# A two-layer decoder trunk: the next tile's input projections ahead of the top-k, and expert retrieval as one stream over the units

## The chip, the cores and the metric

The kernel runs on one core of a Trainium2 chip. The metric is the time of one execution on the device in microseconds (us), as the median of several runs. TensorE is PE in the profile (PEld is its weight load), VectorE is DVE, ScalarE is ACT, GpSimd is POOL and SyncE is SP. Each engine works through its own instruction list in order and waits on semaphores for the others. All numbers are fp32.

## The reference, cut to what matters

Two layers are applied to 512 prompt tokens and to 8 x 4 decode tokens. Per layer:

```
h   = rmsnorm(x, norm1_g) * (1 + sc1) + sh1
mix = concat(gated_deltanet(h @ w_in), sliding_window_attention(h @ w_in)) @ w_out
x   = x + g1 * mix
h2  = rmsnorm(x, norm2_g) * (1 + sc2) + sh2
q   = h2 @ peer_wq                              # 8 heads, 2 halves of 128
s1, i1 = top_k(q_half0 . keys0, 16);  s2, i2 = top_k(q_half1 . keys1, 16)
top_s, pos = top_k(s1[:, None] + s2[None, :], 16);  eidx = i1[..] * 128 + i2[..]
a   = gelu(h2 . peer_u[eidx]) * softmax(top_s)  # 128 experts of each token
x   = x + g2 * sum_k a_k * peer_v[eidx_k]
```

`sc`, `sh` and `g` come from a product of the conditioning vector with `w_ada` ("modulation"), and a final rmsnorm closes the trunk. The retrieval reads one row of 4 KB of `peer_u` and one of `peer_v` for each of 128 experts of each token.

## The kernel before, in words

A unit is one tile of 128 token rows: four prompt tiles and one batch tile (the decode tokens, spread over 128 rows) per layer, so ten units, u = 0 to 9; u = 4 and u = 9 are the batch tiles. A unit has a dense part (`dense`) and a retrieval (`peer`), each written once for each engine as a generator.

The dense part goes through named seams. `norm1`; `conv0` to `conv2`, `swq`, `z`, `misc` are the input projections (PE L1177, L1184, L1189, L1191), called the head below. Then come the convolution, the DeltaNet with seven levels of a triangular inverse (`half`/`level`), attention, the output projection (`wo`), `norm2`, the query projections `wq0` to `wq3` and the product with the keys (`keys`, L1341): the body. Last is the top-k on DVE: `halves` picks the best 16 of 128 for each half, `pairs` the best 16 of 256 sums and their indices, and the gates are closed at L1063. `pairs(0)` stands ahead of the end of the query projections, `pairs(1)` to `pairs(3)`, `halves(3)` and the gates behind it. Weights stream through two slots of 2 MB (`W`, L380, in the order of `CHUNKS`), each refilled when the projection that read it is done.

The retrieval of a unit goes in rounds of two experts: 64 rounds for a prompt tile and 16 for a batch tile, whose 32 tokens are spread over all 128 rows by a trip through DRAM (L413 to L424, "the bounce"). A round is: POOL issues two gathers of `peer_u` and two of `peer_v` of 128 rows of 4 KB (L521, L528); DVE multiplies the `u` rows with h2 and sums (L1092); ACT takes gelu (L716); DVE multiplies with the gate (L1083); ACT makes a diagonal matrix (L709); PE multiplies it with the `v` rows and adds into two PSUM banks `ACC` (L1360). There are four buffers for each of `u` and `v`, and PE is two rounds behind DVE (`LAG`).

`both` and the table `SEAMS` lay the two parts into one order: behind each seam of unit u's dense part stand so many rounds of unit u-1's retrieval. In front of a unit, whatever is left of the last unit's retrieval is drained: PE closes `ACC` (L1374), DVE adds the result to the residual (L1100, L1103), and only then comes the next `norm1` (L800 to L807). DVE copies h2, gates and indices aside at that point (L504, L1076, L1077). Unit 0 has no retrieval beside it (the modulation of layer 1 is put in), unit 5 has the 16 rounds of unit 4's, the others 64; the 16 rounds of unit 9 stand alone at the end, and then the final norm. Units 1 to 3 and 6 to 8 are hardware loops.

## Time and profile before

| | |
|---|---|
| median of 3 runs | 4621.32 us (4618.36 to 4634.27) |
| the profiled execution, its own time | 4632.76 us |
| its span | 4630.9 us |
| busy: PE / DVE / POOL / ACT | 3714.2 / 2710.7 / 2334.0 / 991.5 us |
| moved by DMA | 1533.01 MB, mean 331 GB/s |
| mean granted PE clock | 0.905 |

The profile is one execution. A wait is shown as the idle time of an engine and what released it. The busy time of PE is that of overlapping matmuls, taken once.

### The profile page before, as it was taken

The page shows a single profiled execution, that of the slowest core. Times are in us where ns is not written, and L with a number is a line of the kernel's source. Part 1 is how long each engine was busy: PE and PEld are TensorE (multiplying, and loading weights), DVE is VectorE, ACT ScalarE, POOL GpSimd, SP SyncE. Part 2 cuts the span into 40 slices and gives each one's busy share as a digit, 9 for nine tenths or more (in the row PEclk, how much of TensorE's full clock was granted, in tenths as well). Part 3 has the DMA queues.
Part 4 walks back from the last instruction along what each step waited for, and adds up shares of the span by engine and source line. Part 5 has one row for each costly group of instructions (what it writes and reads, how often), then busy time and mean ns, then how long its engine had stood idle before and what let it go on. Part 6 is the DMA issues. An engine that isn't in the chain of part 4 may idle for free.

```text
span 4630.9 us, 49238 instructions
## 1 busy us (share of the span) xinstructions
PE 3714.2 (80%) x15260; PEld 2196.5 (47%) x15260; DVE 2710.7 (59%) x6327; ACT 991.5 (21%) x2447; POOL 2334.0 (50%) x2216
## 2 busy tenths in 40 slices
PE   7776989698879878988657498869887987898765
PEld 1444545354545444565244455535454544556521
DVE  0226665766567675653735656566666667565374
ACT  0111322132113212321112132113211321232111
POOL 0000675567457755653414167547745775565354
PEclk9888999899989998988879799989998998998988
DMA  7625999899989999979656499989998999997977
GB/s 270 246 80 204 412 397 403 303 409 374 403 317 399 387 332 388 364 288 323 248 222 266 180 399 393 402 309 391 381 377 337 400 375 331 386 364 290 328 260 307
DMA packets 362980, 1533.01 MB, mean 331 GB/s; under 512 B 44760, under 2 KB 46680, under 8 KB 340832
## 3 DMA queue, kind: packets, MB, share of 16 engines
q0 software_dynamic: 313344, 1140.99, 64.8%
q1 hardware_dynamic: 43152, 331.63, 18.6%
q10 hardware_dynamic: 6192, 56.91, 3.3%
q8 instruction: 134, 2.20, 0.2%
q14 instruction: 158, 1.29, 0.1%
HBM read 1509.12 MB, written 24.89 MB: 331 GB/s over the span
## 4 chain that ended last, share of the span: by engine, by line
PE 43%; DVE 21%; DMA 19%; issue 9%; POOL 3%; ACT 3%; SPq 1%; DVEq 0%; POOLq 0%; ACTq 0%
PE ACC L1360 18%; DMA ubuf<-in_peer_u,idxp 6%; DVE ubuf L1092 5%; PE B L1177 5%; DMA W<-in_w_big 4%; DMA vbuf<-in_peer_v,idxp 3%; PE B L1334 3%; PE ACC L1136 3%; PE B L1321 2%; DMA W<-dram_mod 2%; POOL ubuf L521 2%; PE B L1146 2%; POOL vbuf L528 2%; DMA vbuf<-in_peer_v,idxb 2%; PE B L1184 1%
## 5 line engine op out<-in xcount | busy, mean ns | idle before, releaser
L1360 PE MATMUL ACC<-vbuf,diag 128*128 128x512 f32 x4352 | 2069.4, 623 | 412.3 <-ACT diag L709 314.9
L1360 PEld LDWEIGHTS ACC<-vbuf,diag 128*128 128x128 f32 x4352 | 831.2, 200 | 1456.7 <-issue 919.6
L521 POOL DMA_INDIRECT ubuf<-in_peer_u,idxp x1024 | 1110.8, 1085 | 705.6 <-DVE a L1092 306.5
L528 POOL DMA_INDIRECT vbuf<-in_peer_v,idxp x1024 | 1081.5, 1056 | 705.4 <-PE ACC L1360 430.6
L1092 DVE CUSTOM_DVE_ANT_0 ubuf<-ubuf,h2p 128x1024 f32<-128x1024 f32 x1088 | 1295.5, 1223 | 192.2 <-DMA ubuf<-in_peer_u,idxp 148.7
L709 ACT ACTIVATE diag<-ident,a 128x128 f32<-128x128 f32 x1024 | 355.3, 395 | 1235.1 <-DVE a L1083 1187.4
L1177 PE MATMUL B<-hT,W 128*128 128x128 f32 x2560 | 300.7, 280 | 37.9 <-DMA W<-in_w_big 36.5
L1177 PEld LDWEIGHTS B<-hT,W 128*128 128x128 f32 x2560 | 298.4, 196 | 55.7 <-DMA W<-in_w_big 42.5
L1334 PEld LDWEIGHTS B<-hT,W 128*128 128x128 f32 x2560 | 295.3, 194 | 23.3 <-issue 19.7
L1334 PE MATMUL B<-hT,W 128*128 128x128 f32 x2560 | 297.3, 278 | 5.2 <-DMA W<-in_w_big 3.7
L716 ACT ACTIVATE a<-a 128x2 f32<-128x2 f32 x544 | 110.3, 203 | 853.0 <-DVE a L1092 852.6
L504 POOL COPY idxp<-idx 128x64 uint32<-128x64 uint32 x8 | 4.1, 510 | 490.3 <-DVE gate L1063 481.2
L1083 DVE TENSOR_TENSOR a<-a,gatep 128x2 f32<-128x2 f32 x544 | 86.9, 160 | 224.2 <-ACT a L716 215.3
L905 DVE TENSOR_TENSOR uT<-uT,B 128x512 f32<-128x512 f32 x70 | 48.1, 688 | 241.6 <-PE B L1229 241.6
L1321 PE MATMUL B<-W,hT 128*128 128x512 f32 x320 | 140.0, 595 | 7.3 <-ACT hT L678 7.3
L1136 PE MATMUL ACC<-ubuf,small 128*9 128x512 f32 x256 | 116.2, 612 | 34.2 <-DMA ubuf<-in_w_ada 34.2
L832 DVE TENSOR_TENSOR qkvT<-uT,cw 128x1536 f32<-128x1536 f32 x10 | 17.6, 1758 | 195.7 <-ACT uT L574 161.5
L1146 PE MATMUL B<-ident,h 128*128 128x128 f32 x80 | 19.6, 426 | 136.7 <-DVE h L807 136.7
L1228 PE MATMUL B<-U,uT 128*128 128x128 f32 x560 | 116.1, 291 | 4.7 <-ACT U L643 4.7
L980 DVE TENSOR_TENSOR h<-B,W 128x512 f32<-128x512 f32 x20 | 12.9, 686 | 177.4 <-DMA W<-dram_mod 146.5
L1229 PE MATMUL B<-uT,U 128*128 128x128 f32 x560 | 115.0, 289 | 0.0
L993 DVE MAX8 v<-J 128x8 f32<-128x128 f32 x160 | 34.9, 280 | 134.5 <-ACT J L692 134.2
(252 smaller groups left out, 3766.6 us busy)
## 6 DMA issues: line engine op xcount, KB each, us to landing
W<-in_w_big SPq DMA_DIRECT2D x110, 2048.0 KB, 11.0
ubuf<-in_w_ada ACTq DMA_DIRECT2D x16, 2048.0 KB, 8.1
vbuf<-in_w_ada ACTq DMA_DIRECT2D x8, 2048.0 KB, 8.0
ubuf<-in_peer_u,idxp POOLq DMA_INDIRECT x1024, 6.8
vbuf<-in_peer_v,idxp POOLq DMA_INDIRECT x1024, 6.9
W<-dram_mod SPq DMA_DIRECT2D x10, 1536.0 KB
W<-in_w_misc SPq DMA_DIRECT2D x10, 1056.0 KB, 7.9
W<-dram_mod SPq DMA_DIRECT2D x10, 1024.0 KB
```

The costliest lines, as they stand in the source:

```text
L521: g.indirect_dma_start(out=ubuf[:, e // G % R, e % G, :], out_offset=None, in_=ins["peer_u"], in_offset=off).then_inc(u_in[e % SLOTS_UV], 16)
L528: g.indirect_dma_start(out=vbuf[:, v // G % R, v % G, :], out_offset=None, in_=ins["peer_v"], in_offset=off).then_inc(v_in[v % SLOTS_UV], 16)
L709: last = A.activation(diag[:, k % R, j, :], pick[:], ACT.Copy, scale=a4[:, k % R, 2, j:j + 1])
L1092: last = V.tensor_tensor_reduce(row, row, h2p[:], 1.0, 0.0, ALU.mult, ALU.add, a4[:, k % R, 0, j:j + 1])
L1136: last = T.matmul(ACC[n % 2][0:9, :], cT3[:, k, :], w[:, k, :], start=(k == 0), stop=(k == KC - 1))
L1146: last = T.transpose(bank[:, P * j:P * j + P], src(4 * i + j), ident[:])
L1177: last = T.matmul(B[2 + i][:, P * j:P * j + P], blocks(c)[:, j, k, :], hT[:, k, :], start=(k == 0), stop=(k == KC - 1))
L1228: T.matmul(B[2][:, P * hh:P * hh + P], XT[:, hh, :], U1[:, hh, :], start=True, stop=True)
L1229: last = T.matmul(B[3][:, P * hh:P * hh + P], U1[:, hh, :], XT[:, hh, :], start=True, stop=True)
L1321: last = T.matmul(B[i][:], hT[:, k, :], cols(f"wo{i}")[:, k, :], start=(k == 0), stop=(k == KC - 1))
L1334: last = T.matmul(B[(4, 5, 0, 1)[i]][:, P * j:P * j + P], blocks(f"wq{i}")[:, j, k, :], hT[:, k, :], start=(k == 0), stop=(k == KC - 1))
L1360: last = T.matmul(ACC[c][:], diag[:, k % R, j, :], vbuf[:, k % R, j, 512 * c:512 * c + 512], start=False, stop=False, skip_group_check=True)
```

## The change

The dense part of every engine is split in three: `head(u)` (norm1 and the input projections), `body(u)` and `tail(u)` (the top-k from `pairs(0)` on). `program` runs, for each u, `body(u)` and then `head(u + 1)` and `tail(u)` seam by seam side by side. SP's list has no seams any more.

The retrieval is one list of 544 rounds (`ROUNDS`) that is not cut at units. `DUE` says how many rounds are done by the end of each u: none beside unit 0, 54 beside each of units 1 to 4, 48 beside unit 5, 64 beside each of units 6 to 9, and 24 after the last. `due` spreads them over the seams by the shares of `BODY` and `JOINT`. The result of unit u-1 is added to the residual inside round 2 of unit u (`finish`), and POOL instead of SP loads what it needs for that (`LOAD_AT`). h2, gates and indices each have two homes by the parity of the unit (h2 of unit 5 is in a third), and the copies aside are gone. The zero matmuls that opened and closed `ACC` are gone; the first and last matmul of a unit carry the flags. All loops are unrolled. The first units read their input where it lies, without the copy of L297. The final norm of three tiles lies among the last rounds, that of the last two in `finish`.

```
+LOAD_AT = 10
+DUES = L * UNITS
...
-SEAMS = dict(norm1=1, conv0=1, conv1=1, conv2=1, swq=1, z=2, misc=2, qkv=2, qk=2, decay=2, kk=2,
-             **{f"{at}{i}": 1 for i in range(LEVELS) for at in ("half", "level")},
-             ks=1, rhs=1, sup0=0, sup1=0, sup2=0, sup3=0, state=2, scores=2, softmax=3, pv=2, wo=2, norm2=1,
-             wq0=1, wq1=2, wq2=3, wq3=3, keys=2, top0=2, top1=2, top2=1, top3=3)
...
+HEAD = ["norm1", "conv0", "conv1", "conv2", "hswq", "hz", "hmisc"]
...
+BODY = dict(swq=2, z=2, misc=2, qkv=2, qk=3, decay=2, kk=2,
+            **{f"{at}{i}": 1 for i in range(LEVELS) for at in ("half", "level")},
+            ks=1, rhs=2, sup0=0, sup1=0, sup2=0, sup3=0, state=2, scores=3, softmax=3, pv=2, wo=3, norm2=1,
+            wq0=1, wq1=1, wq2=2, wq3=2, keys=1)
+JOINT = dict(zip(HEAD, (2, 2, 1, 2, 1, 2, 1)))
...
+DUE = [0, 54, 108, 162, 216, 264, 328, 392, 456, 520]
+ROUNDS = [(u, k) for u in range(L * UNITS) for k in range(SG if u % UNITS == TILES else PG)]
+RESET_AT = DUE[TILES] - R
...
+def due(u):
+
+    share = BATCH_SHARE if u % UNITS == TILES else SHARE
+    steps, lo, passed = {}, DUE[u - 1], 0
+    for seam, n in share.items():
+        passed += n
+        hi = DUE[u - 1] + (DUE[u] - DUE[u - 1]) * passed // PG
+        steps[seam] = range(lo, hi)
+        lo = hi
+    return steps

...
-        h2 = hz[:, 0:D]
...
-        h2p, g2p, xp = sb("h2p", [P, D]), sb("g2p", [P, D]), sb("xp", [P, D])
+        h2p, g2p, xp = sb("h2p", [P, 2, D]), sb("g2p", [P, D]), sb("xp", [P, D])
...
-        gate, gatep = sb("gate", [P, EXPERTS]), sb("gatep", [P, EXPERTS])
-        idx, idxp = sb("idx", [P, EXPERTS], U32), sb("idxp", [P, EXPERTS], U32)
-        idxb = sb("idxb", [P, EXPERTS // 4], U32)
+        gates = sb("gates", [P, 2, EXPERTS])
+        idxs = sb("idxs", [P, 2, EXPERTS], U32)
...
+        h2s = [hz[:, 0:D] if u == UNITS else h2p[:, u % 2, :] for u in range(DUES)]
...
-            def both(kind, layer, tile, other, table):
-                seams = []
-                for seam in dense(kind, layer, tile, layer * UNITS + tile):
-                    seams.append(seam)
-                    for _ in range(table.get(seam, 0)):
-                        next(other, None)
-                assert seams == list(SEAMS), seams
-                for _ in other:
-                    pass
...
+            for u in range(DUES):
...
+                def meet(seam):
+                    for i in table.get(seam, ()):
+                        step(i)
+                    if u == 0:
+                        for _ in range(MOD_SEAMS.get(seam, 0)):
+                            next(spare, None)
+
...
+                for seam in body(u):
+                    seams.append(seam)
+                    meet(seam)
+                assert seams == list(BODY), seams
+                ahead = head(u + 1) if u + 1 < DUES else iter(HEAD)
+                end = tail(u)
+                for seam in HEAD:
+                    assert next(ahead) == seam
+                    assert next(end) == seam
+                    meet(seam)
+                assert next(ahead, None) is None and next(end, None) is None
...
-            sp.dma_start(outs["xbuf"][0], ins["xs"]).then_inc(x0_in, 16)
...
-            sp.wait_ge(x0_in, 16)
...
+                    if c == "wo0" and layer and tile == 0:
+                        bounce(u - 1)
+                    if c == "mod_b" and batch:
+                        keep_cache(u)
...
-                wait("x_stored", 0)
...
-                sp.dma_start(xp[:], outs["xbuf"][layer + 1, tile]).then_inc(s["xp_in"], 16)
-                sp.dma_start(g2p[:], mod_rows(layer, kind == "batch", 5 * D, D)).then_inc(s["xp_in"], 16)
-                yield
...
+            for e in range(len(ROUNDS) * G + AHEAD_U):
...
+                        if k == LOAD_AT:
...
+                            g.dma_start(xp[:], outs["xbuf"][layer + 1, tile]).then_inc(s["xp_in"], 16)
+                            g.dma_start(g2p[:], mod_rows(layer, batch, 5 * D, D)).then_inc(s["xp_in"], 16)
...
-                    halves(i)
-                    if i:
-                        pairs(i - 1)
...
+                    halves(u, i)
...
+            def tail(u):
+                layer, tile, batch = place(u)
+                wait = waiter(dve, u)
+                idx, gate = idxs[:, u % 2, :], gates[:, u % 2, :]
+                pairs(0)
+                yield HEAD[0]
+                pairs(1)
+                yield HEAD[1]
                 pairs(2)
-                yield "top0"
-                halves(3)
-                yield "top1"
+                yield HEAD[2]
+                halves(u, 3)
+                yield HEAD[3]
                 pairs(3)
-                yield "top2"
...
-                wait("topk_sb", 1)
-                wait("x_out", 0)
-                V.tensor_copy(h2p[:], h2)
-                V.tensor_copy(gatep[:], gate[:]).then_inc(peer_order, 1)
...
-                wait("acc_ps", 1)
...
+                dve.wait_ge(v_acc, SLOTS_UV + G * groups)
...
+                last.then_inc(acc_free, 1)
+                dve.wait_ge(acc_free, u + 1)
...
+                if k == 2 and u:
+                    finish(u - 1)
...
-                wait("x_out", 0)
-                for i in range(2):
-                    T.matmul(ACC[i][:], zeros[:], any_rhs, start=True, stop=False, skip_group_check=True)
...
+                if k == 0 and u:
+                    pe.wait_ge(acc_free, u)
+                for j in range(G):
+                    pe.wait_ge(v_in[i % R * G + j], (i // R + 1) * 16)
+                    for c in range(2):
+                        last = T.matmul(ACC[c][:], diag[:, i % R, j, :], vbuf[:, i % R, j, 512 * c:512 * c + 512],
+                                        start=k + j == 0, stop=k == end - 1 and j == G - 1, skip_group_check=True)
+                    last.then_inc(v_acc, 1)
```

PE, from the end of the retrieval of unit 2 (beside unit 3) to the head of unit 4. ACC<-vbuf,diag are retrieval matmuls, four to an expert; B<-hT,W and B<-W,hT the input projections; L1341 and L1374 of the changed kernel the keys. Before:

```order
L1360 MATMUL ACC<-vbuf,diag 128x512 x4
L1374 MATMUL ACC<-ident,zeros 128x512 x2
L264 REGISTER_ALU
L264 COMPARE_AND_BRANCH
L1146 MATMUL B<-ident,h 128x128 x8
L1365 MATMUL ACC<-ident,zeros 128x512 x2
L1177 MATMUL B<-hT,W 128x128 x64
L1360 MATMUL ACC<-vbuf,diag 128x512 x4
L1177 MATMUL B<-hT,W 128x128 x32
L1360 MATMUL ACC<-vbuf,diag 128x512 x4
L1177 MATMUL B<-hT,W 128x128 x32
L1360 MATMUL ACC<-vbuf,diag 128x512 x4
```

Now, in the changed kernel's own lines, from the last key product of unit 3 on:

```order
L1374 MATMUL B<-decay,J 128x128 x4
L1387 MATMUL ACC<-vbuf,diag 128x512 x4
L1169 MATMUL B<-ident,h 128x128 x8
L1387 MATMUL ACC<-vbuf,diag 128x512 x8
L1191 MATMUL B<-hT,W 128x128 x32
L1387 MATMUL ACC<-vbuf,diag 128x512 x8
L1191 MATMUL B<-hT,W 128x128 x64
L1387 MATMUL ACC<-vbuf,diag 128x512 x8
L1191 MATMUL B<-hT,W 128x128 x32
L1387 MATMUL ACC<-vbuf,diag 128x512 x4
L1198 MATMUL B<-W,hT 128x512 x8
L1387 MATMUL ACC<-vbuf,diag 128x512 x8
```

The closing and opening products with zeros are gone, and the retrieval rounds go on across the place where one unit's dense part ends and the next one's head begins.

DVE at the same place. L1092 and L1083 are a round of retrieval, L1100 and L1103 the result of the old unit, L800 to L804 norm1 of the next. Before, from the last gate of the top-k of unit 3 (rows of the last three of its rounds left out):

```order
L1062 RECIPROCAL small<-small 128x8 [waits dve_order]
L1063 TENSOR_TENSOR gate<-gate,small 128x128 [waits dve_order]
L1083 TENSOR_TENSOR a<-a,gatep 128x2 [waits gelu_sb]
...
L1083 TENSOR_TENSOR a<-a,gatep 128x2 [waits gelu_sb]
L1100 TENSOR_TENSOR h2p<-ACC,g2p 128x512 [waits xp_in,acc_ps]
L1100 TENSOR_TENSOR h2p<-ACC,g2p 128x512
L1103 TENSOR_TENSOR xp<-xp,h2p 128x1024 [waits peer_order]
L800 ISA h,small<-x 128x1024 [waits in_mod_a,x_in]
L800 ISA small 128x1
```

Now, from the last round of the body of unit 3:

```order
L1092 TENSOR_TENSOR a<-a,gates 128x2 [waits gelu_sb,dve_order]
L1133 ISA ubuf,a<-ubuf,h2p 128x1024 [waits u_in6]
...
L820 ISA h,small<-x 128x1024 [waits in_mod_a,x_in]
L820 ISA small 128x1
L821 TENSOR_SCALAR small<-small 128x1 [waits dve_order]
L824 SCALAR_TENSOR_TENSOR h<-x,small,W 128x1024 [waits dve_order]
L827 TENSOR_TENSOR h<-h,W 128x1024 [waits dve_order]
L1039 CAST if<-i 128x64
L1040 TENSOR_TENSOR J<-v 128x512
L1012 MAX ts<-J 128x8 [waits dve_order]
```

Norm1 of the next tile has moved from behind the whole top-k and the drained retrieval to ahead of `pairs(0)`.

The load of the old residual row. In SP's list before, between the weights of the next unit:

```order
L380 DMA W<-in_w_big 128x4096 [waits wq_ps]
L287 REGISTER_ALU [waits x_stored]
L430 ISA [waits x_mid]
L430 DMA xp<-dram_xbuf 128x1024
L431 DMA g2p<-dram_mod 128x1024
L380 DMA W<-in_w_big 128x4096 [waits h_normed]
```

Now, in POOL's list, between the gathers:

```order
L535 DMA vbuf<-in_peer_v,idxs 128x1024 [waits v_acc]
L520 DMA xp<-dram_xbuf 128x1024 [waits x_stored,x_mid]
L521 DMA g2p<-dram_mod 128x1024
L526 DMA ubuf<-in_peer_u,idxs 128x1024 [waits dots]
L535 DMA vbuf<-in_peer_v,idxs 128x1024 [waits v_acc]
```

SP's weight loads no longer stand behind the wait for the stored residual; POOL's gathers now do.

## Rows read from the trace of the kernel before

**Rows 1.** Page, part 1: busy us, share of span, instructions.

```profile
PE 3714.2 (80%) x15260; PEld 2196.5 (47%) x15260; DVE 2710.7 (59%) x6327; ACT 991.5 (21%) x2447; POOL 2334.0 (50%) x2216
```

**Rows 2.** Windows by unit: stretch, length, busy us (instructions), PEclk, DMA share, GB/s.

```profile
0.00:116.00 116.00, 84.69 (x192) 17.64 (x192) 10.84 (x16) 2.83 (x3) 2.40 (x14) 0.97 0.72 270
116.00:452.00 336.00, 247.02 (x1154) 153.23 (x1154) 138.37 (x364) 42.25 (x69) 0.41 (x1) 0.83 0.46 174
452.00:897.00 445.00, 379.37 (x1482) 217.59 (x1482) 288.57 (x672) 106.25 (x269) 283.16 (x270) 0.93 0.96 377
...
1788.00:2303.00 515.00, 429.00 (x1894) 275.55 (x1894) 301.28 (x688) 113.70 (x292) 267.74 (x255) 0.90 0.86 318
2303.00:2642.00 339.00, 205.00 (x1098) 151.00 (x1098) 169.11 (x433) 56.89 (x118) 71.65 (x73) 0.81 0.57 214
...
4496.00:4598.00 102.00, 68.80 (x136) 24.11 (x136) 45.17 (x85) 14.35 (x48) 62.52 (x63) 0.92 0.91 345
```

**Rows 3.** Windows inside units: head, body, top-k of unit 1; bodies of 4 and 8.

```profile
454.60:521.50 66.90, 63.89 (x355) 47.22 (x356) 34.28 (x48) 15.21 (x33) 46.51 (x41) 0.95 0.99 403
521.50:815.40 293.90, 264.02 (x1029) 149.14 (x1028) 186.53 (x424) 77.82 (x199) 189.38 (x182) 0.95 1.01 400
815.40:876.00 60.60, 33.21 (x64) 13.72 (x63) 55.26 (x177) 8.35 (x24) 32.61 (x33) 0.79 0.82 304
...
1857.40:2220.80 363.40, 315.58 (x1441) 207.46 (x1440) 196.50 (x428) 82.92 (x218) 193.45 (x183) 0.90 0.88 323
...
3608.10:3892.20 284.10, 259.20 (x1029) 148.83 (x1028) 182.68 (x409) 77.07 (x195) 194.60 (x181) 0.97 0.98 384
```

**Rows 4.** Windows of L1360 alone (PE, PEld): head and body of unit 1.

```profile
454.60:521.50 66.90, 18.09 (x40) 7.29 (x40) 0.95 0.99 403
521.50:815.40 293.90, 180.30 (x376) 70.80 (x377) 0.95 1.01 400
```

**Rows 5.** Groups of instructions in unit 6 (2642 to 3085): busy, mean ns | idle before.

```profile
L1360 PE MATMUL ACC<-vbuf,diag 128*128 128x512 f32 x512 | 243.1, 624 | 42.6 <-ACT diag L709 37.5 <-DMA vbuf<-in_peer_v,idxp 5.1
L1092 DVE CUSTOM_DVE_ANT_0 ubuf<-ubuf,h2p 128x1024 f32<-128x1024 f32 x128 | 152.2, 1223 | 15.1 <-DMA ubuf<-in_peer_u,idxp 14.9 <-DVE gatep L1077 0.2
...
L1092 DVE DVE_READ_ACCUMULATOR2_ANT a<- 128x1 f32 x128 | 10.6, 83 | 0.0
L1083 DVE TENSOR_TENSOR a<-a,gatep 128x2 f32<-128x2 f32 x64 | 10.2, 159 | 27.9 <-ACT a L716 26.6
```

**Rows 6.** Chain of waits around the end of unit 6: start, us, what.

```profile
3022.84 0.61 DVE J L1021
...
3032.21 0.69 DVE pf L1038
...
3038.27 0.80 DVE v L993 x4
...
3042.95 0.87 DVE i L1006 x4
...
3060.42 20.25 PE ACC L1360 x40
...
3085.82 5.83 issue
```

**Rows 7.** DVE in order of time, start of unit 2, then of unit 4.

```profile
1346.40 1.23 DVE L800 CUSTOM_DVE_ANT_0 h<-x 128x1024 f32<-128x1024 f32 x1 [4.95 <-issue]
...
1788.24 1.22 DVE L800 CUSTOM_DVE_ANT_0 h<-x 128x1024 f32<-128x1024 f32 x1
```

**Rows 8.** Start of the program in order of time: ACT.

```profile
11.29 0.26 ACT L546 ACTIVATE small<-small 128x72 f32<-128x72 f32 x1 [9.25 <-DMA small<-in_cT]
```

**Rows 9.** SP, then DVE, behind the last top-k in order of time.

```profile
4476.74 0.36 SPq L413 DMA_DIRECT2D dram_b_idx<-idx  x1
...
4490.05 0.64 SPq L424 DMA_DIRECT2D hz<-dram_b_h  x1
...
4611.13 1.23 DVE L1116 CUSTOM_DVE_ANT_0 h<-W 128x1024 f32<-128x1024 f32 x1 [13.53 <-DMA W<-in_gfin]
```

753 lines of the change are left out of this document (367 added, 386 removed).

## The prediction, as it was put on record before the changed kernel ran

> **What bounds the kernel now.** I read the page first, then windows by unit, windows inside units, the groups of one unit, and the chain of waits where two units meet.
>
> PE is busy for 80% of the span, DVE for 59%, POOL for 50% [rows 1]: no engine is full. The windows by unit [rows 2] show why. A prompt unit with 64 rounds beside it takes 445 us at a DMA share of 0.96 and 374 GB/s. Unit 0 takes 336 us with 174 GB/s, and unit 5, which has only 16 rounds beside it, takes 339 us with 214 GB/s: the dense part alone is a chain of latencies of over 300 us, whatever lies beside it. The work is badly spread: 0, 64, 64, 64, 64, 16, 64, 64, 64, 64 rounds.
>
> Inside a full unit there are two regimes [rows 3]. In the head (66.9 us) and the body (293.9 us) of unit 1 the DMA share is 0.99 to 1.01 at 400 GB/s, and PE is busy for 90 to 95%. In the top-k behind the body (60.6 us) DVE is busy for 55.3 us, but PE only for 33.2 and the rate falls to 304 GB/s. Then comes the seam between two units: in unit 6 PE drains 20.25 us of retrieval, and DVE stands 5.83 us before it starts the next norm1 [rows 6]. From 3060 to 3092 nothing of the next unit's dense part moves. So the body is bound by transfers; the top-k is bound by DVE; and the head waits for a top-k with which it shares no data. The batch body is another case: 363.4 us, share 0.88, 323 GB/s, PE 315.6 busy: a chain on PE and DVE, not transfers.
>
> **The change, part by part.** Prices of a round: it moves 4 gathers of 128 x 4 KB, 2.10 MB, so 5.25 us at 400 GB/s. On PE 3.8 us (243.1 / 64) and on DVE 2.7 us (152.2 + 10.6 + 10.2, over 64) [rows 5].
>
> Body of a prompt unit. Before it holds 47 rounds (376 instructions of 8 to a round) [rows 4]. The six run from 279 to 294 us; I take 289, the mean of the two shown [rows 3]. The shares give the body 53/64 of a unit's rounds. With 54 rounds beside it that is 44.7, 2.3 fewer: 289 - 12 = 277. With 64 it is 53, six more: 289 + 31 = 320. Unit 5 gets 40, seven fewer: 252, above the 192.7 us that its body takes now with some 14. This prices a round by transfers, since the share is at 1; by PE alone it would be 3.8, and the difference of 1.4 us x 6 is in the range. `pairs(0)` leaves the body (10 us of DVE, which had room: 186.5 of 293.9).
>
> Body of a batch unit. Not bound by transfers, so fewer rounds save PE's price: 363 - 2.3 x 3.8 = 354 for unit 4. For unit 9 six more cost between 3.8 and 5.25 each; with the larger, 363 + 31 = 394.
>
> The joint part (head of the next unit beside the top-k). It holds 9 rounds of 54, 11 of 64, 8 of 48. By engine:
> DVE: four `pairs` of 10.1 us (3022.84 to 3032.90), `halves` 5.5 (3038.27 to 3043.82) [rows 6], norm1 5 (four passes of 1.2), gates 2: 53 us, plus 9 x 2.7 = 77. In the top-k of unit 1 DVE is busy for 0.91 of the time [rows 3], so 85; with 11 rounds 91.
> PE: the head of unit 1 has 63.9 busy, 18.1 of it retrieval [rows 3, 4], and 1.9 the opening products with zeros (four instructions of the shape of L1360, half a round's price), which go: 44, plus 9 x 3.8 = 78; with 11 rounds 86.
> Transfers: 18.9 MB of gathers and 13.7 MB of weights (conv1, conv2, swq, z, misc, wo0, wo1): 32.6 MB, 81 us; with 11 rounds 92.
> So three resources want 77 to 92 us at once (9 or 11 rounds), and each engine works in order, so they will not fit perfectly. From below 85 (91) and from above 127, which is head plus top-k one after the other as now (66.9 + 60.6). I take 95 with 9 rounds, 103 with 11, 92 in unit 5, nearer to the lower end, because head and body show that PE can be 0.90 to 0.95 busy while transfers are at 1. In unit 9 there is no head: DVE 48 + 30 = 78, over 0.91: 90 with its handoffs.
>
> The seam. Drain, branch (4.95 us before norm1 of unit 2, none before that of unit 4, which is no loop start [rows 7]) and the copies aside go out of the path. `finish` takes their place: in round 2 of the next owner DVE waits until PE has done all but three rounds, then two passes of 0.7 us free `ACC`, while PE's next add waits. Queued behind that wait are DVE's dense steps and the dots of the next round. That is some 3 us at nine places, at PE and DVE both; I put it into the joint figures. POOL now waits at `LOAD_AT` for a store issued in round 4 of the same owner, six rounds (30 us) earlier: nothing. Its gathers are queued behind; POOL is busy for 283 of 445 us, and two more issues of about 1 us are covered.
>
> Start. Modulation and unit 0 end at 452 [rows 2]. The joint part there carries norm1 (5) and `pairs(0)` (10) behind the keys. ACT stands 9.25 us for cT, which lies in the queue behind the copy of the input [rows 8]; that copy is gone, for which I take 5, between 0 and 9, and another 2 for layer 1's weights asked for earlier. 460.
>
> Batch handover of unit 4. Its bounce is waited for only in round 256, 40 rounds into unit 5's 48, where now unit 5 starts with an idle retrieval: covered. SP stands in the bounce before it loads wo0, which is used at the end of the body: covered by some 200 us.
>
> End. Before, bounce (4476.7 to 4490.7 plus landing), 16 rounds in 102 us [rows 2], and the final norm, for which DVE stands 13.53 us [rows 9]. Now 24 rounds: 102 + 8 x 5.25 = 144. POOL runs four rounds ahead, so about four rounds, 21 us, cover the bounce of 14 us and its landing. Final norm of one tile and a store: 12. 156, as much as now.
>
> Sum: 460 + 3 x (277 + 95) + (354 + 95) + (252 + 92) + 3 x (320 + 103) + (394 + 90) + 156 = 460 + 1116 + 449 + 344 + 1269 + 484 + 156 = 4278, against the profiled execution's 4632.76. That one is 11 above the median of 4621.32. So 4267; I say 4270.
>
> **Rivals.**
> A, transfers hide everything. After 452 us 1443 MB remain (1533 less 270 x 116 and 174 x 336 [rows 2]). At 400 GB/s 3608 us. The two batch bodies run at 323 instead of 400 GB/s, 70 us each: 140. With 460 and 12: 4220, less 11: 4210. For it: share 1 in all prompt bodies. Against: the joint part has no slack on DVE.
> B, 400 GB/s does not last. Whole units move 374 GB/s, and the body of unit 8 is at 384 with a share of 0.98 [rows 2, 3]. If 374 is what a mix of gathers and weights can hold, 1443 MB take 3858 us; with 460, 12 and 140 it is 4470, less 11: 4460. Against: the loss in whole units lies in the top-k, where DVE and not the share of 1 is the limit.
> The Trainium skill (DMA: Bandwidth & Descriptors, the table at its head) names about 358 GB/s as the limit of HBM for a core, and 435 for the fabric. By 358 the sum of rival B would be about 4640 and the change worth nothing; this case's trace does not agree with that limit for a core alone: 400 to 403 GB/s in stretches of 67 and 294 us [rows 3].
> C, slower: the joint part does not overlap. PE's head needs h from DVE, hT from ACT and banks that the key copies free; DVE holds a 10 us `pairs` between two rounds of dots, and POOL may only run four rounds ahead. If head and top-k go one after the other and each unit keeps its drain, the joint part is 127 + 24 = 151 instead of 95 to 103. Eight times 55 us: 4270 + 440 = 4710. It decides from 139 us for the joint part (351 us over eight, on top of 95). For it: PE is only 0.55 busy in today's top-k. Against: PE idles there because nothing but 8 rounds is in its list.
> D, no gain: joint part near 139, 4620.
>
> **Numbers.** Forecast 0.50, A 0.22, B 0.16, D 0.04, C 0.08. The forecast's own range is 4200 to 4370 (joint part 85 to 110, bodies by either price). Over the cases, 4140 to 4470: it holds A and most of B. A measurement of this kernel tells 0.3%, 14 us, from no change. Faster 0.88, within 0.04, slower 0.08.
>
> **What would show it.** The time from one unit's norm1 to the next: 372 in layer 0, 344 for unit 5, 423 in layer 1, 449 and 484 for the batch units. DMA share at 0.97 or more in the joint parts, and no drop of the rate to 304. Body of units 1 to 3 at 277, joint part at 95: a joint part over 110 with DVE busy for over 90% says the top-k still binds; with PE waiting for DVE's h or for banks, it is C. PE's busy time should fall by some 38 us (opening and closing products of ten units at 3.8). Wrong would be: bodies that grow although their rounds fall, or a rate under 385 GB/s at a share of 1 (B).

## The result, and the profile after

The changed kernel takes 4342.44 us (median of four runs, 4338.44 to 4352.3), the kernel before 4623.06 beside it (4618.36 to 4634.27). The ratio is 0.9393, with a 95% interval of 0.937 to 0.9416: 281 us less. The forecast was 4270, the range 4140 to 4470.

The page of the changed kernel, parts 1 and 3 (beside [rows 1]):

```profile
span 4336.6 us, 45555 instructions
...
PE 3660.1 (84%) x15180; PEld 2168.1 (50%) x15180; DVE 2698.8 (62%) x6307; ACT 1034.7 (24%) x2478; POOL 2348.3 (54%) x2218
...
DMA packets 362538, 1527.72 MB, mean 352 GB/s; under 512 B 44952, under 2 KB 46872, under 8 KB 340512
```

The engines do the work of before, less the opening and closing products: PE falls from 3714.2 to 3660.1 us. The span falls by 294 us, so 240 us of the gain are idle time of PE that went. Windows of the changed kernel by unit; a body runs from the last of misc's products to the last key product, a joint part from there to the later end of top-k and next head. The columns are those of [rows 2]. In order: body and joint part of unit 0, of unit 2, body of unit 4, body and joint part of unit 5, body of unit 6, of unit 9, and the rest behind unit 9's top-k.

```profile
172.60:397.80 225.20, 180.94 (x813) 108.45 (x811) 83.79 (x176) 34.77 (x57) 0.00 (x0) 0.87 0.44 161
397.80:472.70 74.90, 60.21 (x347) 43.48 (x345) 53.51 (x186) 8.40 (x15) 0.00 (x0) 0.91 0.51 187
852.60:1129.50 276.90, 245.56 (x996) 142.83 (x995) 187.23 (x406) 80.83 (x194) 189.20 (x177) 0.96 1.00 393
1129.50:1224.60 95.10, 84.01 (x403) 55.98 (x401) 74.22 (x215) 21.00 (x48) 42.25 (x42) 0.93 0.96 378
1606.60:1976.50 369.90, 307.82 (x1407) 202.34 (x1406) 201.59 (x421) 86.64 (x214) 192.50 (x177) 0.89 0.87 316
2070.00:2339.90 269.90, 235.26 (x963) 139.21 (x962) 177.49 (x397) 77.42 (x182) 170.03 (x157) 0.94 0.97 379
2339.90:2435.90 96.00, 78.35 (x387) 53.45 (x385) 69.01 (x196) 19.10 (x42) 37.19 (x37) 0.91 0.89 330
2435.90:2758.70 322.80, 280.81 (x1068) 155.71 (x1067) 211.96 (x455) 88.88 (x221) 226.05 (x211) 0.96 1.00 392
3706.10:4096.50 390.40, 335.41 (x1480) 213.58 (x1479) 227.02 (x480) 95.14 (x243) 228.14 (x212) 0.92 0.92 342
4172.30:4336.60 164.30, 107.73 (x216) 40.35 (x214) 82.84 (x158) 36.96 (x92) 99.95 (x97) 0.91 0.93 353
```

The top-k of [rows 3], 60.6 us with 33.2 us of PE and 304 GB/s, is gone. In its place and in that of the head stand 95 us with 84 us of PE, 74 of DVE and 378 GB/s (unit 2). The joint parts of units 1 to 8 move 330 to 412 GB/s at a DMA share of 0.89 to 1.02; in unit 9's, which has no head, the share is 0.77 and the rate 277 GB/s.

The periods from one unit's end to the next are 379.9, 371.9 and 382.1 us for units 1 to 3, 463.4 for unit 4, 365.8 for unit 5, 420.1, 417.5 and 432.5 for units 6 to 8, and 466.3 for unit 9. The periods of the runs below are read from each run's trace in the same way. They are those of one execution each, and a unit that a run does not touch can move by some 5 us.

### The profile page after: what moved, and what is told of

Its sections match the earlier page's. It is cut to its first block, busy times and chain, and to the rows that moved or that the text cites. A ratio compares the mean times of both kernels' runs of the same rounds, so it can differ in the third digit from the quotient of the medians.

```text
span 4336.6 us, 45555 instructions
## 1 busy us (share of the span) xinstructions
PE 3660.1 (84%) x15180; PEld 2168.1 (50%) x15180; DVE 2698.8 (62%) x6307; ACT 1034.7 (24%) x2478; POOL 2348.3 (54%) x2218
## 4 chain that ended last, share of the span: by engine, by line
PE 48%; DVE 21%; DMA 14%; issue 7%; POOL 6%; ACT 4%; SPq 0%; DVEq 0%; POOLq 0%; ACTq 0%
PE ACC L1387 20%; DVE ubuf L1133 6%; PE B L1191 6%; DMA vbuf<-in_peer_v,idxs 5%; PE B L1367 4%; DMA ubuf<-in_peer_u,idxs 4%; PE ACC L1159 3%; DMA W<-in_w_big 3%; PE B L1354 3%; POOL ubuf L526 3%; POOL vbuf L535 3%; PE B L1198 2%; PE B L1222 1%; PE B L1169 1%; DVE qkvT L854 1%
## 5 line engine op out<-in xcount | busy, mean ns | idle before, releaser
L1387 PE MATMUL ACC<-vbuf,diag 128*128 128x512 f32 x4352 | 2092.6, 629 | 381.4 <-ACT diag L725 221.2
L526 POOL DMA_INDIRECT ubuf<-in_peer_u,idxs x1088 | 1181.8, 1086 | 1396.8 <-issue 735.1
L535 POOL DMA_INDIRECT vbuf<-in_peer_v,idxs x1088 | 1150.2, 1057 | 566.0 <-issue 325.8
L1133 DVE CUSTOM_DVE_ANT_0 ubuf<-ubuf,h2p 128x1024 f32<-128x1024 f32 x960 | 1141.8, 1221 | 183.1 <-DMA ubuf<-in_peer_u,idxs 182.6
L1367 PEld LDWEIGHTS B<-hT,W 128*128 128x128 f32 x2560 | 296.4, 195 | 31.3 <-issue 29.6
L1092 DVE TENSOR_TENSOR a<-a,gates 128x2 f32<-128x2 f32 x544 | 86.4, 159 | 186.4 <-ACT a L733 182.7
L1133 DVE CUSTOM_DVE_ANT_0 ubuf<-ubuf,hz 128x1024 f32<-128x1024 f32 x128 | 152.8, 1221 | 43.9 <-DMA ubuf<-in_peer_u,idxs 43.7
L1261 PEld LDWEIGHTS B<-U,uT 128*128 128x128 f32 x560 | 94.9, 203 | 40.1 <-issue 26.7
L1256 PEld LDWEIGHTS B<-uT,BT 128*128 128x128 f32 x560 | 74.3, 196 | 60.4 <-issue 37.1
```

Source lines behind the costliest of these rows:

```text
L526: g.indirect_dma_start(out=ubuf[:, i % R, e % G, :], out_offset=None, in_=ins["peer_u"], in_offset=off).then_inc(u_in[e % SLOTS_UV], 16)
L535: g.indirect_dma_start(out=vbuf[:, v // G % R, v % G, :], out_offset=None, in_=ins["peer_v"], in_offset=off).then_inc(v_in[v % SLOTS_UV], 16)
L1133: last = V.tensor_tensor_reduce(row, row, h2s[u], 1.0, 0.0, ALU.mult, ALU.add, a4[:, i % R, 0, j:j + 1])
L1261: T.matmul(B[2][:, P * hh:P * hh + P], XT[:, hh, :], U1[:, hh, :], start=True, stop=True)
L1367: last = T.matmul(B[(4, 5, 0, 1)[i]][:, P * j:P * j + P], blocks(f"wq{i}")[:, j, k, :], hT[:, k, :], start=(k == 0), stop=(k == KC - 1))
L1387: last = T.matmul(ACC[c][:], diag[:, i % R, j, :], vbuf[:, i % R, j, 512 * c:512 * c + 512], start=k + j == 0, stop=k == end - 1 and j == ...
```

## The experiments

**The old spread, and head and top-k one after the other.** The first edit only changes the table that says which rounds lie beside which unit. The second changes `program`: `tail` to its end, then `head`, and 17 of 64 rounds in the two in place of 11 (its shares `BODY` and `JOINT` are changed for that, and the spread by up to two rounds a unit, six fewer in unit 6).

```
-DUE = [0, 54, 108, 162, 216, 264, 328, 392, 456, 520]
+DUE = [0, 64, 128, 192, 256, 272, 336, 400, 464, 520]    # old_spread
+DUE = [0, 56, 111, 167, 222, 270, 328, 392, 456, 520]    # one_after_other

-                for seam in HEAD:
-                    assert next(ahead) == seam
-                    assert next(end) == seam
-                    meet(seam)
+                joint = [i for seam in HEAD for i in table.get(seam, ())]
+                taken = len(joint) * 8 // 17
+                for n, part, mine in ((0, end, joint[:taken]), (1, ahead, joint[taken:])):
+                    for j, seam in enumerate(HEAD):
+                        assert next(part) == seam
+                        for i in mine[len(mine) * j // len(HEAD):len(mine) * (j + 1) // len(HEAD)]:
+                            step(i)
```

> The changed kernel, but with the retrieval handed out to the units as before: 64 rounds in each of units 1 to 4, 16 in unit 5, 64 in units 6 to 8, 56 in unit 9, 24 behind it (now: 54 in units 1 to 4, 48, then 64 each, 24). Head beside top-k, and one stream, as in the changed kernel. Theory T (the transfers set a prompt unit, a round costs 5.25 us there wherever it is put; unit 5 has far fewer bytes than its dense work needs time): units 1 to 3 +52 us each, unit 4 +42, unit 5 only -75 because its dense work remains, unit 9 -40: sum +83, 4425 us. Rival E (the engines' order sets it, a round costs its 3.8 us of TensorE in every unit): the rounds are only moved about, +152 - 122 - 30 = 0, 4342 us within 15.

Measured: 4484.62 us, ratio to the kernel before 0.9692 (0.9665 to 0.972). The even spread is worth 142 us, not 83 and not 0. Units 1 to 3 grow by 48.5, 61.4 and 59.0 us, unit 4 by 27.1, unit 5 falls by 72.9; but units 6 to 8, which hold 64 rounds in both, grow as well, by 17.0, 14.2 and 9.2. Windows of 20 us ahead of the same place, the end of a top-k (unit 2 with the old spread, then the changed kernel) show why:

```profile
1313.20:1333.20 20.00, 20.00 (x68) 11.29 (x66) 4.97 (x14) 5.76 (x13) 0.00 (x0) 1.00 0.55 194
```

```profile
1204.60:1224.60 20.00, 20.00 (x68) 11.31 (x66) 5.63 (x16) 6.24 (x14) 11.90 (x12) 1.00 0.93 354
```

With the old spread a unit's last round is also the last of its owner. The next rows' indices are not there before this top-k ends, POOL issues nothing (x0), and the rate falls to 194 GB/s. In the changed kernel the stream is 8 to 40 rounds behind, so at a unit's end GpSimd, which runs four rounds ahead, still has rounds whose indices are there, and loads go on across it. That part of the spread's worth, 40 us in units 6 to 8 alone, I had not seen.

> The changed kernel, but the next tile's head is issued behind the whole top-k, on every engine, as it was before; the rounds that lie in head and top-k are 17 of 64 as before (8 in the top-k, 9 in the head), not 11; one stream and the even spread are kept (56, 55, 56, 55, 48, 58, then 64 each: up to two rounds moved towards unit 1). Theory T (transfers set a prompt unit, so what lies beside what on the engines matters little): head 61 + top-k 57 + body 256 = 374 us for a unit of 54 rounds, against 372 now; 4342 + 0 to 90, centre 4380 us. Rival E (the overlap of head and top-k is what the change is worth): a unit longer by 127 - 95 = 32 us, nine of them, +290, 4630 us.

Measured: 4572.9 us, 0.9889 (0.9871 to 0.9907): 230 us above the changed kernel. Rival E's mechanism holds, at 80% of its size (230 of 290 us). Windows of unit 2: body, top-k, next head:

```profile
911.30:1182.20 270.90, 239.55 (x981) 141.60 (x980) 179.60 (x399) 76.43 (x188) 172.69 (x163) 0.94 0.98 381
1182.20:1246.70 64.50, 35.19 (x62) 14.15 (x61) 59.67 (x180) 7.90 (x23) 26.00 (x26) 0.76 0.66 236
1246.70:1317.90 71.20, 66.25 (x366) 48.33 (x365) 23.82 (x48) 15.93 (x34) 35.05 (x34) 0.98 1.00 401
```

95 us became 135.7, though the body gave up rounds; unit 2 is 34.7 us longer, unit 0, with no round at all, 31.3, units 7 and 8 are 21 longer. In the top-k alone transfers run at 236 GB/s and PE, without work for 29 of the 64.5 us, has a granted clock of 0.76; in the changed kernel's joint part it is 0.93. Some 24 of the 230 us lie from unit 9 on, where there is no next head: nine rounds stand alone behind that top-k.

**The emptying at each unit's end**, on the old spread, and then all three together.

```
+                if 0 < u < DUES - 1 and flush:      # in program, behind head and tail
+                    flush(u - 1)                    # VectorE: gated(last round); finish(u)
                                                     # ScalarE: diagonals(last round); store(u)
                                                     # TensorE: add(the last two rounds)
```

> The run with the old spread, and besides the stream is emptied at the end of units 1 to 8 as before: the last gate product, the last two additions on TensorE, the closing of the tile on VectorE and its store stand at the unit's end and not behind the next tile's first rounds. Theory T: each emptying costs what the chain showed at the end of unit 6 before, 20 to 25 us, in which few transfers run; eight of them, +180 us on the run with the old spread, about 4605 us. Rival: since the next head has been done by then, and GpSimd's loads are issued by the dot products of the next rounds alone, an emptying costs a round or two, 5 to 10 us each: +40 to 80, about 4490 us.

Measured: 4567.45 us, 0.9875 (0.985 to 0.9901): 83 above the old spread, 10 us an emptying. That is just above the rival's 5 to 10 us and far from the 20 to 25. The chain of [rows 6] had shown 20.25 + 5.83 us, but PE's 20.25 us were its own retrieval work, which is done anyway, later or earlier; the stand around it seems to be what is lost. The prices of the units scatter, from -3.5 (unit 1) to +24.3 (unit 5).

> Old spread, emptying at each unit's end, and the head behind the whole top-k with 17 of 64 rounds in the two: all three parts of the change's order undone (the straight code without loops, the two homes and the weights' order of the change stay). Both theories must come near the kernel before here, 4623 us, if these three parts are the change: 4590 to 4650. By theory T the step from the run without serial order to this one is small (0 to 60 us); by rival E it is +290, and the whole would be at 4780 to 4900, which would mean that the loops or something else in the kernel before had made it faster.

Measured: 4762.99 us, 1.0293 (1.0275 to 1.0311). This is 195 above the run before, and 135 above the kernel before, which it was meant to equal. So the three parts undone do not give back the old kernel, and the sum 230 + 142 + 83 = 455 is no account of the 281 us. Two things in the traces differ. From unit 9's start the kernel before needs 576.8 us, this one 633.8: of the same 80 rounds left, 24 and not 16 lie behind unit 9. Eight rounds at 5.25 us there in place of 2.8 beside unit 9 (old_spread) would be 20 of these 57 us, by estimate; the rest is open. The other is the place of the convolution. It is the line below of VectorE, read ahead of and around the start of unit 7: first in the kernel before, where the last projection of the head ends at 3160.1; then in this run, where it ends at 3204.1.

```profile
L834 DVE TENSOR_TENSOR J<-uT,cw x3: 1755/1758/1759, 3129.7 to 3139.5; 128x1536 f32<-128x1536 f32 x3
```

```profile
L865 DVE TENSOR_TENSOR J<-uT,cws x3: 1752/1757/1758, 3225.7 to 3235.1; 128x1536 f32<-128x1536 f32 x3
```

Before, VectorE convolved 30 us ahead of the head's end, beside the last projections; in the changed order `body` begins behind the head, and the convolution comes 8 us after it (22 in this run). The changed kernel must do so, since the convolution's scratch `sc` belongs to the top-k until then. Units 2, 3, 5 and 8 are 13, 25, 21 and 23 us longer in this run than in the kernel before. That the convolution is the cause of this is argued, not tested. So the three parts are shown each by its own run, but what the rest of the change (no loops, the convolution behind the head, the weights' order) costs is not taken apart.

**What a round costs.** Three runs ask whether transfers set the bodies. The first gathers only half of each V row:

```
-                    g.indirect_dma_start(out=vbuf[:, v // G % R, v % G, :], out_offset=None, in_=ins["peer_v"],
+                    g.indirect_dma_start(out=vbuf[:, v // G % R, v % G, 0:512], out_offset=None, in_=ins["peer_v"],
...
-                        last = T.matmul(ACC[c][:], diag[:, i % R, j, :], vbuf[:, i % R, j, 512 * c:512 * c + 512],
+                        last = T.matmul(ACC[c][:], diag[:, i % R, j, :], vbuf[:, i % R, j, 0:512],
```

> The changed kernel, but of each expert's V row only the first half is gathered and multiplied twice: a quarter of the retrieval's bytes less, the same work on TensorE, VectorE and ScalarE (the second half of the sum is wrong by that). Theory T (transfers at 390 to 400 GB/s set the bodies, the clock and the order of the engines do not): the waits for u and v rows go, 12 to 18 us in each of units 1 to 3, 40 to 60 in each of units 6 to 8, and the last 24 rounds go at some 4 us in place of 5.1: together -180, about 4160 us. Rival E (the engines' order sets it and the waits for rows would be replaced by waits for diagonals and sums): at most -40, 4300 us.

Measured: 4309.31 us, 0.932 (0.9305 to 0.9336): 33 us. Theory T as written (-180 us) falls, and Rival E's "at most -40" holds; a quarter of the retrieval's bytes is worth under 1%. Body of unit 7, then VectorE's longest wait in it:

```profile
2854.20:3173.60 319.40, 281.36 (x1068) 156.26 (x1067) 214.13 (x465) 89.78 (x223) 231.89 (x211) 0.96 0.89 312
```

```profile
DVE ubuf L1133 <- DMA ubuf<-in_peer_u,idxs: 37.5, 26, 7.0
```

The rate fell from 391 to 312 GB/s and the DMA share from 1.00 to 0.89, yet VectorE still stands 37.5 us for u rows (46.4 in the changed kernel's unit 7). So the DMA engines have room, and something else paces the rows. GpSimd (POOL) in order of time, in the changed kernel inside unit 7 and in this run among the last rounds (start, duration):

```profile
2953.52 0.94 POOL L535 DMA_INDIRECT vbuf<-in_peer_v,idxs  x1 [0.31 <-issue]
2954.76 0.94 POOL L526 DMA_INDIRECT ubuf<-in_peer_u,idxs  x1 [0.30 <-issue]
2956.00 0.94 POOL L535 DMA_INDIRECT vbuf<-in_peer_v,idxs  x1 [0.30 <-issue]
```

```profile
4283.44 0.95 POOL L535 DMA_INDIRECT vbuf<-in_peer_v,idxs  x1 [0.30 <-issue]
4284.70 0.94 POOL L526 DMA_INDIRECT ubuf<-in_peer_u,idxs  x1 [0.31 <-issue]
4285.94 0.95 POOL L535 DMA_INDIRECT vbuf<-in_peer_v,idxs  x1 [0.30 <-issue]
4287.20 1.99 POOL L526 DMA_INDIRECT ubuf<-in_peer_u,idxs  x1 [0.30 <-issue]
```

A gather takes GpSimd at the least 0.94 us and 0.30 before the next, 1.24 us, for a row of 4 KB and of 2 KB alike. Four are 4.97 us. That is the floor and not the mean. Over the changed kernel's whole trace a gather takes 1.07 us, so 1.37 with the 0.30, or 5.5 us a round. The longer ones stand beside VectorE: the 869 gathers with no VectorE instruction of over 1 us beside them take 0.94 us on average, the 1307 others 1.16, and 516 of the 528 gathers over 1.05 us are among those. No run takes VectorE's work away, so this is read from the trace and not tested. In this run (half_v), from 4200 to 4300 us, GpSimd takes 1.50 us a gather and is never idle but for the 0.30 us, while its DMA engines are not full:

```profile
4230.00:4290.00 60.00, 43.19 (x89) 16.56 (x87) 27.31 (x54) 10.61 (x34) 48.11 (x42) 0.94 0.87 284
```

The changed kernel's last rounds, VectorE in order of time, two dot products to a round:

```profile
4295.91 1.23 DVE L1133 CUSTOM_DVE_ANT_0 ubuf<-ubuf,h2p 128x1024 f32<-128x1024 f32 x1 [1.33 <-DMA ubuf<-in_peer_u,idxs]
4298.47 1.23 DVE L1133 CUSTOM_DVE_ANT_0 ubuf<-ubuf,h2p 128x1024 f32<-128x1024 f32 x1 [0.89 <-DMA ubuf<-in_peer_u,idxs]
4301.02 1.23 DVE L1133 CUSTOM_DVE_ANT_0 ubuf<-ubuf,h2p 128x1024 f32<-128x1024 f32 x1 [1.32 <-DMA ubuf<-in_peer_u,idxs]
```

2.56 us each, 5.12 us a round, 410 GB/s. Here the DMA share is 1.03 (4295 to 4310 us) and GpSimd is full as well, with gathers of 0.94 and 1.01 us in turn, so these rows cannot tell which of the two sets the 5.12. The next run takes from both:

```
+                    if v % G == 0 or v < SLOTS_UV:          # the second V row only in the first R rounds
                         g.indirect_dma_start(out=vbuf[...
...
-                    pe.wait_ge(v_in[i % R * G + j], (i // R + 1) * 16)
+                    pe.wait_ge(v_in[i % R * G + j], (1 if j else i // R + 1) * 16)
```

> The changed kernel, but the second V row of a round is gathered in the first four rounds only and its old contents are multiplied after that (the output is wrong by it): three gathers a round in place of four, so a quarter of the retrieval's bytes less as in the run with half V rows, and a quarter of GpSimd's gather instructions less besides. Theory G (two ceilings stand side by side: four gathers of 1.24 us, 4.97 us of GpSimd a round, and 2.10 MB at 400 to 410 GB/s, 5.1 to 5.25 us; taking the bytes alone met the other ceiling at once and gave 33 us): now both fall to 3.7 to 3.9 us a round, below TensorE's 3.8 and the dependent steps; the waits for u rows in the three units 6 to 8 (40 us each) and for v rows go, the 24 last rounds fall by 1.2 us each (28 us): together -150, about 4190 us. Rival E (the order of the dense work sets the bodies and neither ceiling matters): as with half V rows, 4310 us within 15.

Measured: 4183.78 us, 0.9041 (0.9022 to 0.9059): 159 us less than the changed kernel, where the bytes alone had given 33. Theory G, with its -150, holds. Fewer gathers with the same bytes were not run, so whether the gathers alone would have given this is not shown. Bodies of units 2 and 7, then what VectorE waits for in the latter:

```profile
833.90:1108.20 274.30, 246.64 (x995) 144.16 (x994) 186.86 (x406) 80.83 (x194) 148.39 (x134) 0.95 0.88 320
2787.70:3082.00 294.30, 273.00 (x1067) 155.86 (x1066) 212.14 (x465) 89.42 (x223) 181.56 (x160) 0.97 0.92 342
```

```profile
DVE ubuf L1134 <- DMA ubuf<-in_peer_u,idxs: 5.2, 1, 5.2
```

Unit 7's body falls from 321.5 to 294.3 us, with PE busy for 93% of it. GpSimd's gathers with 0.30 us each fill 289 us of the first and 229 of the second. Unit 2's stays: 276.9 to 274.3. So a unit with 64 rounds is paced by the rows; one with 54 by PE and its hand-offs, the rows just keeping up. The even spread had put layer 0 at the point where the two meet.

> The changed kernel with 5 of 64 rounds in the joint part of head and top-k in place of 11, the other six in the body (at ks, wo, norm2, wq0, wq1, keys). If the joint part is full (VectorE 74 and TensorE 84 us busy of 94), it loses 5 rounds of 3.8 us, 19 us, and the body, where transfers are full, gains 5 rounds of 5.25, 26 us: +7 us per unit, nine units, about +60, 4400 us. Rival: the joint part is set by the chain of top-k and projections through the shared banks and shrinks by 10 us at most: +16 per unit, 4490 us. Second rival: the body takes them in its holes: 4342 us or less.

```
-JOINT = dict(zip(HEAD, (2, 2, 1, 2, 1, 2, 1)))
+JOINT = dict(zip(HEAD, (1, 1, 1, 1, 1, 0, 0)))      # and one more at ks, wo, norm2, wq0, wq1 and keys
```

Measured: 4377.79 us, 0.9468: 35 above the changed kernel, between the first answer (+60) and the second rival's none. Unit 7: the joint part falls by 19.8 us (96.0 to 76.2, PE 70.05 busy of it), the body grows by 25.6 (321.5 to 347.1): net 5.9, as priced. The joint part is nearly full on PE (92%). But the loss is not nine times the same: unit 2's sum is unchanged, unit 5 is 8 us shorter, and units 3, 8 and 9 are 21, 13 and 9 us longer. In units 3 and 8 the slow load of mod_a (below) stands at the body's end; that it is the reason was not tested.

**Where rounds are cheap.** 

```
-DUE = [0, 54, 108, 162, 216, 264, 328, 392, 456, 520]
+DUE = [0, 51, 102, 152, 216, 264, 326, 388, 450, 520]
```

> The changed kernel with 3, 3 and 4 rounds taken from units 1, 2 and 3 and 10 given to unit 4, and 2 taken from each of units 6 to 8 and 6 given to unit 9 (51, 51, 50, 64, 48, 62, 62, 62, 70, 24 behind). Theory T: a round costs 5.25 us or more in a prompt unit, where the transfers are full, and 2.8 in a batch unit, by the run with the old spread (27 us for 10 rounds in unit 4): -84 + 45 = -39, 4303 us. Rival (a round costs every unit the same): 4342 us within 10.

Measured: 4307.95 us, 0.9326 (0.9309 to 0.9343): 34 us less. Units 1 to 3 lose 32.7 us with 10 rounds, units 6 to 8 lose 26.8 with 6; unit 4 gains 21.1 with 10, unit 9 4.4 with 6. A round is worth 3.3 us in a prompt unit of layer 0, 4.5 in one of layer 1, 2.1 and 0.7 in a batch unit. These are rough: units 1, 2 and 3 gave 5.3, 1.3 and 3.3 us a round, and unit 5, whose rounds stayed, moved by 4.5 us.

**The batch tiles' modulation rows.** The longest waits in the body of the changed kernel's unit 4 (us in total, times, longest), PE's for h2 and DVE's for mod_b:

```profile
PE B L1169 <- DVE h2p L827: 21.6, 1, 21.6
...
DVE h L997 <- DMA W<-dram_mod: 32.3, 1, 32.3
```

The windows of that load, 1889.3 to 1910.7, and of the same bytes read from one row (the run one_row, below):

```profile
1889.30:1910.70 21.40, 9.60 (x23) 3.99 (x21) 0.00 (x0) 0.00 (x0) 7.80 (x9) 0.83 1.05 187
```

```profile
1881.10:1902.50 21.40, 17.55 (x50) 8.22 (x49) 12.78 (x22) 4.28 (x10) 12.34 (x12) 0.92 1.03 422
```

In the first the DMA share is 1.05 and the rate 187 GB/s: the packets beside that load are slow too (0.35 us for 4 KB, 0.16 in the second).

```
+                    if c in ("mod_a", "mod_b") and batch:                             # row_by_row
+                        for b in range(NB):
+                            sp.dma_start(dst[SLOTS * b:SLOTS * b + SLOTS, :],
+                                         outs["mod"][layer, 1 + b, rows[0] * D:rows[0] * D + n].partition_broadcast(SLOTS)).then_inc(w_in[c], 16)
...
-                        src = mod_rows(layer, batch, rows[0] * D, n)
+                        src = outs["mod"][layer, 1 if batch else 0, rows[0] * D:rows[0] * D + n].partition_broadcast(P)    # one_row
```

> The changed kernel, but in the two batch tiles the modulation rows for the 128 partitions (mod_a, 1 MB, and mod_b, 1.5 MB, eight rows of the modulation tensor, each read by 16 partitions) come by eight transfers, one row after the other, not by one transfer over all eight rows. In the changed kernel's trace mod_b takes 21.4 us in a batch tile against 5.5 in a prompt tile of the same size, mod_a 15 against 4.3, and the gathers beside them take 0.35 us a packet in place of 0.17. Theory M (many rows read at once collide in the memory): each row alone goes at the prompt tile's speed: body of unit 4 and 9 shorter by some 16 us each and the bodies of units 3 and 8 by 10: 4342 - 52 = 4290 us. Rival N (the slow stretch comes from the cache copies just ahead of it, or from rows read by 16 partitions whatever the order): no change, 4342 us within 10.

Measured: 4324.11 us, 0.9359 (0.9344 to 0.9375): 18 us less; this interval and the changed kernel's overlap, and unit 4's period is unchanged (463.0 against 463.4), so no gain is shown. mod_b lands in 16.3 us, not 21.4, and not 5.5: up to 15 of its packets are in flight at once, and each still takes 1.19 us, where a packet of one_row (next) takes 0.46.

> The changed kernel, but in the batch tiles the modulation rows mod_a and mod_b of all 128 partitions are those of the first sequence, read by one transfer as in a prompt tile (the batch outputs are wrong by it). Same bytes, same packets, same place behind the cache copies. Theory M (reading eight different rows at once makes the slow stretch): mod_b lands in 5.5 us, mod_a in 4.3, no stretch at 170 GB/s; about -40 us over two batch tiles and the bodies ahead of them, 4300 us. Rival N (what stands beside it, the cache copies above all): mod_b stays at 20 us and the time at 4342.

Measured: 4287.4 us, 0.9273 (0.9258 to 0.9289): 55 us less. mod_b's 128 packets start within 5.1 and 5.3 us (units 4 and 9), mod_a's within 4.2 and 5.0, behind the same cache copies. Theory M holds: with one row in place of eight, each read by 16 partitions, the slow stretch is gone. The traces show two parts of it. In the changed kernel never more than 8 packets of mod_b are in flight at once, in one_row 16. The Trainium skill (DMA: Bandwidth & Descriptors, "Why a DMA increments its semaphore by 16 and not by 1") says that the number of DMA engines a transfer uses is the largest, up to 16, that divides the outermost dimension of both its sides, which for a source of eight rows would be eight. The trace agrees, and so does row_by_row, whose transfers of 16 partitions each have up to 15 packets in flight and take 16.3 us in place of 21.4. The other part the rule does not explain: a packet of mod_b took 1.19 us there, 1.08 in the changed kernel and 0.46 in one_row, and the 4 KB packets beside it 0.48, 0.35 and 0.16. Why packets slow down stays open.

**A candidate.**

```
+DUE = [0, 50, 100, 148, 216, 264, 325, 386, 447, 522]                # best: with row_by_row's loads
+BATCH_SHARE = ... | dict(wo=8, ks=0, half0=0, half2=0, half4=0, half6=0)    # best_wo: in addition
```

> A candidate: the changed kernel with rows 1 to 8 of the modulation loaded one after the other in batch tiles, and more rounds in the batch units (50, 50, 48, 68, 48, 61, 61, 61, 75, 22 behind; now 54, 54, 54, 54, 48, 64, 64, 64, 64, 24). By the two runs alone (-18 and -34 us), and by a further 8 rounds at a gain of 1.5 to 2.5 us each (4.5 to 5.3 us in a prompt unit, 2.2 to 2.8 in a batch unit): 4342 - 18 - 34 - 15 = 4275 us. If the batch units are full by now (DMA share 0.93 and 0.96 in the run before), it stops at 4290 us.

Measured: 4286.39 us, 0.9268 (0.9246 to 0.929). It beats both kernels: 56 us below the changed one, 340 below the one before. It is near what its two parts gave alone (-52), and the second of the two answers, 4290; its five executions spread from 4272 to 4303, so the rounds moved further brought nothing that can be told.

> The candidate with, in the batch tiles, five more of 64 rounds behind the output projection (where TensorE waits 20 us for VectorE, which waits for mod_b) in place of one each at ks and four of the triangular steps. If TensorE's wait there is a hole that rounds can fill, 5 rounds of 3.8 us in each batch unit, up to 19 us each: -20 to -35 us against the candidate, 4245 us. Rival: the rows for these rounds come late, since mod_b's load slows the gathers at that place, and the triangular steps get holes of their own: no change within 8 us.

Measured: 4329.86 us, 0.9362 (0.9348 to 0.9375): 43 us worse than the candidate. The first answer had the sign wrong; the rival had the mechanism, but at no cost beyond 8 us. Unit 9's body, the candidate's and this one's:

```profile
3655.40:4064.40 409.00, 354.79 (x1543) 214.49 (x1542) 247.28 (x521) 102.04 (x267) 261.09 (x243) 0.95 0.98 369
```

```profile
3666.60:4095.50 428.90, 370.93 (x1544) 226.90 (x1543) 247.91 (x520) 102.80 (x267) 265.57 (x244) 0.92 0.92 349
```

PE's wait for h2 shrank from 11.1 to 4.9 us, but VectorE's wait for u rows grew from 26.5 to 50.4. So a bunch of rounds at one place asks for rows faster than they come. That the steps left without a round then let the stream idle was not read out by itself. A hole in PE's time is no place for rounds unless the rows for it have landed.

## Why the prediction was right, and where it was off

Of the 72 us between 4270 and 4342, 59 are in the sum: 4278 was forecast for the span, 4336.6 measured. The other 14 are the step from the span to the median: for the kernel before the profiled execution was 11 us above its median, for the changed one it is 4 below.

The forecast of 4270 was 72 us low; that it is as near as this is partly luck, since errors of both signs cancel, as the terms show.

Start: 460, measured 472.7. cT now lands at once (ScalarE starts at 2.75 us in place of 11.29), but the modulation ended only some 7 us earlier and unit 0's joint part, which no retrieval fills, takes 74.9 us: head and top-k meet there for the first time, and I had charged it only with norm1 and one `pairs`.

Units 1 to 3: 1116, measured 1134. Body and joint part came out as forecast in unit 2, 276.9 and 95.1 against 277 and 95. The 18 us lie in unit 1, where TensorE stands 26.2 us for the first diagonal, since the stream begins empty, and in unit 3 (282.9 and 99.2), where mod_a of the batch tile slows the transfers for 15 us. The joint part stands on the engines, as said: PE 84, DVE 74 us busy of it. Its DMA share was 0.94 and 0.96 in units 1 and 2, not 0.97.

Unit 4: 449, measured 463.4. The batch body did not fall with its rounds: 369.9 against 363.4 before, where 354 was forecast. The slow load of mod_b is not the reason, since it took 22 us in the trace of before as well, though it was there to be seen: without it (one_row) the body takes 354.5 us. A likely one is the convolution, which now lies inside the body and which the sum put at nothing. The first product behind it (L1169, waiting for `qkv`) starts 39.8 us into the body, 15.1 before, and ahead of it PE stands 2.7 and 6.9 us for diagonals and 3.5 for `qkv`, where before it stood 6.7 for `qkv` alone. That was read, not tested.

Unit 5: 344, measured 365.8, the largest error. The step that failed is "seven fewer: 252", each at 5.25 us. Its body took 269.9, and with three gathers a round still 264.2: it is paced by PE and its hand-offs and not by the rows, and against unit 2's body its five rounds fewer saved 7 us, 1.5 each. Below some 54 rounds a round taken away saves less than the price: 10 fewer in three units saved 3.3 us each (to_batch). Ten more in each of these units cost 5.6 each (old_spread), in which the stop at the unit's end is contained.

Units 6 to 8: 1269, measured 1270.1. That is luck: the three bodies were forecast at 960 us and took 982 (322.8, 321.5 and 337.8), the three joint parts at 309 and took 288 (97.3, 96.0 and 94.8). Two rounds more beside head and top-k cost nearly nothing, so the 103 us were too high. Unit 9: 484, measured 466.3. Its body came out near, 390.4 against 394, again by two errors, a base 16 us too low (unit 4) and rounds at 5.25 us each where ten more than in unit 4 cost 20.5 us together. The 18 us lie in the joint part, 75.8 us in place of 90, with DVE busy for 69.9 where 78 was charged.

End: 156, measured 164.3. The last rounds are 5.12 us each, near the 5.25 priced. No wait for the bounce shows in VectorE's list. What stands there is the final norm of the first tile, which was laid behind the fourth of the last rounds and whose row SP asks for only behind the bounce; GpSimd then waits 11.2 us for the next dot product:

```profile
4211.85 1.23 DVE L1097 CUSTOM_DVE_ANT_0 h<-W 128x1024 f32<-128x1024 f32 x1 [16.86 <-DMA W<-dram_xbuf]
```

The sum had put these three norms at nothing.

The seam: 10 us a unit in the new order, not the 24 of rival C. The overlap: 230 us by its own run. Rival C's 440 us counted the drain in; by the prediction's own 127 us against 92 to 103 it is some 235, which is what was measured. C's point of decision, a joint part of 139 us, was nearly met by one_after_other at 135.7, but not by the change.

The price itself, "5.25 us by transfers", had about the right size for a full unit and only half of its reason. Rival A, everything hidden behind 400 GB/s, and rival B, a lower lasting rate, both took the bytes for the only pace. With a quarter fewer bytes the kernel stays at 4309; GpSimd's 4.97 us a round at the least, 5.5 on average, stand right beside. It could be read before: in the trace of the kernel before a gather takes 1.07 us on average, with 0.3 us idle before each, under "issue".

PE's busy time fell by 54 us, not 38. The 80 opening and closing products took 0.76 us each in the trace of before, 50 us together, where they were charged like retrieval products. The granted clock rose from 0.905 to 0.932 on average, but the 4352 retrieval products did not get shorter by it (623 and 629 ns on average).
